# The adaLN shift's row by 16 narrow products and a sum over partitions, a fifth late slot, and another order of splits in the opening

## The edit

- The tile `"b"` is gone from both passes. The shift is held as 32 columns per block of 128 rows: 16 copies of the high part and 16 of the low remainder. One product of these 32 columns with the high part and one with the low part of the other operand, for each of eight blocks, gives 32 rows in PSUM. ScalarE copies them to SBUF, one float32 product with ones sums them over the partitions, and ScalarE takes the result out times 1/16.
- The kv pass has the order 1 to 7, 0, 8, 9 (before: 1 to 6, b, 0, 7, 8, 9). Orders of loads, turns, scalings and splits on all engines follow it.
- At the start TensorE does 24 transposes of the identity into an unused bank (`keep_busy`).
- The second half of the kv weights is split before or between the activations it meets, and two of the context's masks change places.
- A fifth late slot lies over the memory of the own tile and is filled after unit 12. In the tail ScalarE makes the high part of piece 6 before it goes on to head 1.

```diff
-SLOTS = 9
-LATE_FROM = {4: 4, 7: 4, 5: 8, 8: 8}
+SLOTS = 10
+LATE_FROM = {9: 2, 4: 4, 7: 4, 5: 8, 8: 8}
...
-KV_SEQ = [1, 2, 3, 4, 5, 6, "b", 0, 7, 8, 9]
+
+KV_SEQ = [1, 2, 3, 4, 5, 6, 7, 0, 8, 9]
 NI = len(KV_SEQ)
-I_SHIFT, I_OWN = KV_SEQ.index("b"), KV_SEQ.index(0)
-X_SEQ = [t for t in KV_SEQ if t != "b"]
+I_SHIFT, I_OWN = 6, KV_SEQ.index(0)
+X_SEQ = KV_SEQ
...
-SC_SEQ = [1, "b"] + [t for t in range(2, T)]
+SC_SEQ = list(range(1, T))
...
-X_LOTS = (slice(0, 7), slice(7, 9), slice(9, 10))
+X_LOTS = (slice(0, 8), slice(8, 9), slice(9, 10))
 COLS = 32
+
+TWINS = COLS // 2
...
+        with ExitStack() as a:
+            late_own = raw_lo(a, "w9", [P, HALF])
...
-        w, ada_w = {}, []
+        w, ada_w = {9: (None, late_own[1], late_own[0])}, []
...
+            shift_cols = sb(m, "shift_cols", [P, KT, COLS], F32R)
...
+        def shift_twins():
+            return col[:, 1, :].unsqueeze(2).to_broadcast([P, KT, TWINS])
...
+                if SLOT[n] == 9 and PREV[n] is None:
+                    wait_used(sp, N_RG + 2 * RG_SIDES - 1)
+                elif SLOT[n] in LATE_FROM and PREV[n] is None:
...
+            load_x(7)
             load_w(N_RQ)
-            load_x(7)
...
+                if m == T + LATE_FROM[9]:
+                    load_w(N_WV)
...
+            def high_shift():
+                act.wait_ge(cols_out, 4)
+                act.copy(shift_cols[:, :, 0:TWINS], shift_twins()).then_inc(h_hi, 1)
+
+            def shift_sums_out(dst, bank, no):
+                act.wait_ge(kv_done, no)
+                act.copy(dst[0:COLS, :], ps[0:COLS, bank, :]).then_inc(kv_out, 1)
+
+            def shift_total_out(dst, bank, no):
+                act.wait_ge(kv_done, no)
+                act.activation(dst[:], ps[:, bank, :], ACT.Copy, scale=1.0 / TWINS).then_inc(kv_out, 1)
...
+            mask_slot(mask_of(XT), XT - 1)
             for i in range(2):
+                hi_kvw(N_KV + 1, i)
                 high_x(i, 1)
-            for half in range(2):
-                hi_kvw(N_KV + 1, half)
-            mask_ctx(0)
+            mask_slot(mask_b[:, 1, :], XT - 1 + CT)
...
+            high_late(6)
             squares_y(1)
             root_y(1)
             high_y(0)
-            high_late(6, 7, 8)
+            high_late(7, 8)
...
+            def low_shift():
+                dve.wait_ge(h_hi, SHIFT_SPLIT)
+                dve.tensor_tensor(shift_cols[:, :, TWINS:COLS], shift_twins(), shift_cols[:, :, 0:TWINS].bitcast(F32),
+                                  ALU.subtract).then_inc(h_lo, 1)
...
-            for i in range(2):
-                raw_x(i, 1)
-            for i in range(2):
-                low_x(i, 1)
-            for half in range(2):
-                lo_kvw(N_KV + 1, half)
+            raw_x(0, 1)
+            lo_kvw(N_KV + 1, 0)
+            low_x(0, 1)
+            raw_x(1, 1)
+            lo_kvw(N_KV + 1, 1)
+            low_x(1, 1)
...
+            def keep_busy(n):
+
+                turn([ps[:, 5, 0:P]] * n, [ident[:]] * n)
...
+                    if m == 0 and k == 3:
+                        keep_busy(8)
...
+            def shift_sums(bank, mov):
+
+                terms = [(k, part) for k in range(KT) for part in range(2)]
+                for k, part in terms:
+                    ins = pe.matmul(ps[0:COLS, bank, :], shift_cols[:, k, :], mov(k)[part],
+                                    start=(k, part) == terms[0], stop=(k, part) == terms[-1])
+                ins.then_inc(kv_done, 1)
+
+            def shift_total(bank, sums_of, no):
+
+                pe.wait_ge(kv_out, no)
+                pe.wait_ge(zeroed, 6)
+                pe.matmul(ps[:, bank, :], ones[0:COLS, :], sums_of[0:COLS, :], start=True, stop=True).then_inc(kv_done, 1)
...
             turn_x(0)
             ada_rows(0)
+            keep_busy(6)
             ada_cols(0)
+            keep_busy(6)
             turn_x(1)
+            keep_busy(4)
...
+            kv_rows_out(4)
+            squares(7)
+            high_shift()
+            root(0)
+            high_x(6)
+            hi_w(N_RQ)
+            kv_rows_out(5)
+            c_row(0)
+            c_row(1)
+            shift_sums_out(bkv, 0, SHIFT_SUMS)
+            high_x(7)
...
+                if o == 4:
+                    shift_total_out(bq, 3, QUERY_SHIFT_TOTAL)
                 high_sc(o)
                 if o == 3:
-                    squares_k(0)
-                    hi_w(N_AQ)
-                elif o == 4:
-                    act.wait_ge(sc_done, UNIT_OF["b"] + 1)
-                    act.copy(bq[:], ps[:, 4 + UNIT_OF["b"] % 4, :]).then_inc(bq_out, 1)
+                    shift_sums_out(bq, 2, QUERY_SHIFT_SUMS)
...
                     spread_c(0)
                     spread_c(1)
+                    pe.wait_ge(h_raw, raw_no(6))
+                    pe.wait_ge(h_lo, SHIFT_SPLIT)
+                    shift_sums(0, lambda k: piece(N_KV + k // 4, k % 4))
...
                 elif i == 6:
                     spread_c(2)
                     spread_c(3)
+                    shift_total(1, bkv, SHIFT_SUMS)
...
             scores(1, range(2, RH))
+            shift_sums(2, lambda k: both(qp, lambda v: v[:, k, :]))
             for o in range(2, NU):
                 scores(o)
...
                 scores(o)
-                if o in (5, 6):
+                if o == 2:
+                    shift_total(3, bq, QUERY_SHIFT_SUMS)
+                if o in (4, 5):
                     for kh in range(2):
-                        project(N_AQ + 2 * (o - 5) + kh, o - 5, own)
+                        project(N_AQ + 2 * (o - 4) + kh, o - 4, own)
```

More of the change, by code:

```diff
@@ L354, in w_in_of @@
         def w_in_of(n):
-            return w_in[6 if SLOT[n] == 8 else SLOT[n]]
+            return ada_in[0] if SLOT[n] == 9 else w_in[6 if SLOT[n] == 8 else SLOT[n]]
         def loads_of(n):
-            return LOAD_NO[n] + (2 if SLOT[n] == 8 else 1)
+            return LOAD_NO[n] + (2 if SLOT[n] in (8, 9) else 1)
         def w_high(n):
@@ L408, in build_program @@
             sem(n) for n in ("x_squared", "x_ms", "x_rms", "x_scaled", "c_ready", "x_turned", "h_raw", "h_hi", "h_lo", "c_raw"))
-        cT_spilled, cT_in, sc_hi, sc_lo, bq_out, p_added, p_scaled, p_summed, sum_out = (
-            sem(n) for n in ("cT_spilled", "cT_in", "sc_hi", "sc_lo", "bq_out", "p_added", "p_scaled", "p_summed", "sum_out"))
+        cT_spilled, cT_in, sc_hi, sc_lo, p_added, p_scaled, p_summed, sum_out = (
+            sem(n) for n in ("cT_spilled", "cT_in", "sc_hi", "sc_lo", "p_added", "p_scaled", "p_summed", "sum_out"))
         rq_out, rq_turned, rqT_hi, rqT_lo, qn_done, qn_out, qn_turned, qp_hi, qp_lo = (
@@ L460, in no_of, with raw_no, kv_no, unit_bank @@
         def no_of(i, half=0):
+            return raw_no(i, half) + (i >= I_SHIFT)
+        def raw_no(i, half=0):
             return 1 + i + 2 * half if i < 2 else i + 3
[L464 to L470, removed]
+        SHIFT_SPLIT = raw_no(I_SHIFT)
+        SHIFT_SUMS, SHIFT_TOTAL = I_SHIFT + 1, I_SHIFT + 3
+        QUERY_SHIFT_SUMS, QUERY_SHIFT_TOTAL = NI + 3, NI + 4
+        def kv_no(i):
+            return i + 1 + (i >= I_SHIFT) + (i > I_SHIFT)
+        def unit_bank(o):
+            return 4 + (o + 1) % 4
         def loop_memory_free(eng):
@@ L652, in _ @@
                     load_w(SIDE_AT[m] + 3)
-            for n in range(N_WV, NS):
+                if m == T + LATE_FROM[9]:
+                    load_w(N_WV)
+            for n in range(N_WV + 1, NS):
                 load_w(n)
-                if n == N_WV + 6:
-                    sp.wait_ge(op_unit, UNITS)
-                    sp.dma_start(x_own[:], tokens[0]).then_inc(x_own_in, 16)
+            sp.wait_ge(op_unit, UNITS)
+            sp.dma_start(x_own[:], tokens[0]).then_inc(x_own_in, 16)
             for ch in range(2):
@@ L672, in _ @@
             pool.memset(b_shift[:], 0.0).then_inc(zeroed, 1)
+            pool.memset(ones[:], 1.0).then_inc(zeroed, 1)
             def lo_w(n):
@@ L722, in _ @@
             add_scores(1)
-            pool.memset(ones[:], 1.0).then_inc(zeroed, 1)
             add_scores(2)
@@ L833, in high_x @@
                 t = KV_SEQ[i]
-                if t == "b":
-                    act.wait_ge(cols_out, 4)
-                elif t < XT:
+                if t < XT:
                     act.wait_ge(h_raw, raw_no(i, half or 0))
                 else:
-                    act.wait_ge(x_turned, turns(i))
-                if KV_SEQ[i] != 0 and i >= 2:
-                    act.wait_ge(kv_done, max(m for m in range(i) if m % 2 == i % 2 and m != I_OWN) + 1)
+                    act.wait_ge(x_turned, i + 1)
+                if t != 0 and i >= 2:
+                    act.wait_ge(kv_done, kv_no(max(m for m in range(i) if m % 2 == i % 2 and m != I_OWN)))
                 ks = slice(0, KT) if half is None else slice(4 * half, 4 * half + 4)
-                src = spread_col(1) if t == "b" else raw_of[t][:, ks, :] if t < XT else turned_x(i)
```

(134 more changed lines are left out.)

19 lines of the change are left out of this document (9 added, 10 removed).

## The program it belongs to

```python
shift, scale, gate = adaln_params(c, w_ada, b_ada)
hx = rms_norm(x, norm_w) * (1 + scale[:, None]) + shift[:, None]
hc = rms_norm(ctx, norm_w) * (1 + scale_c) + shift_c
px = hx @ w_in
```

## The kernel as it stood

| what | before |
|---|---|
| median of 3 runs | 458.27 us (457.6 to 458.53) |
| profiled execution, its own time | 458.17 us |
| span of its slowest core (core 6) | 456.4 us |
| spans of the 8 cores | 451.6 to 456.4 us |
| mean granted TensorE clock, all cores | 0.994 to 1.000 |
| TensorE matmul busy | 423.5 us, 93% |
| VectorE busy | 301.8 us, 66% |
| ScalarE busy | 283.7 us, 62% |
| GpSimd busy | 166.6 us, 37% |

### One profiled run, no edit

One profiled execution on the slowest core, in us unless ns is written; L12 is line 12 of the kernel. 1 busy time (PEld: TensorE's weight loads), 2 busy tenths in 40 slices (PEclk: granted clock), 3 DMA queues, 4 the chain that ended last, 5 costly groups with the idle time before them and its releaser, 6 DMA issues.

```text
span 456.4 us, 5349 instructions; the slowest of 8 cores (451.6 to 456.4 us)
## 1 busy us (share of the span) xinstructions
PE 423.5 (93%) x2070; PEld 336.7 (74%) x2070; DVE 301.8 (66%) x299; ACT 283.7 (62%) x391; POOL 166.6 (37%) x109
## 2 busy tenths in 40 slices
PE   1787999999989999999988999899999999999986
PEld 1246777778869888887867986686888888868764
DVE  0345553789884299479767544479765655998985
ACT  2456997467564584461789945779735650977650
POOL 2000002172697339336045710449658690000000
PEclk9998999999999999999999999999999999999999
DMA  7989555045757103512683564584475576999931
GB/s 187 344 263 349 170 199 199 31 137 230 257 216 243 54 0 111 203 55 64 221 307 105 180 219 176 206 277 161 147 233 171 148 291 205 318 341 337 352 152 46
DMA packets 18191, 90.21 MB, mean 198 GB/s; under 512 B 2411, under 2 KB 3947, under 8 KB 9206
## 3 DMA queue, kind: packets, MB, share of 16 engines
q1 hardware_dynamic: 16992, 89.08, 56.8%
q10 hardware_dynamic: 1174, 0.79, 0.7%
HBM read 87.24 MB, written 2.62 MB: 197 GB/s over the span
## 4 chain that ended last, share of the span: by engine, by line
PE 66%; DVE 14%; ACT 10%; DMA 5%; issue 4%; SPq 0%; ACTq 0%; DVEq 0%
PE ps L1702 48%; PE ps L2045 11%; DMA w_raw<-stream_dram 5%; DVE w_lo L1215 5%; PE ps L1714 4%; ACT w_hi L771 4%; PE ps L1753 1%; DVE p_lo L1596 1%; ACT soft L1066 1%; DVE own_raw L1283 1%; DVE w_lo L1221 1%; DVE opT_raw L1575 1%; DVE opT_raw L1566 1%; DVE xs L1285 1%; ACT v_hi L1060 0%
## 5 line engine op out<-in xcount | busy, mean ns | idle before, releaser
L771 ACT CAST w_hi<-w_raw 128x2048 fp32r<-128x2048 f32 x56 | 106.4, 1910 | 14.5 <-PE ps L1702 7.4
L1215 DVE TENSOR_TENSOR w_lo<-w_raw,w_hi 128x2048 fp32r<-128x2048 f32 x43 | 108.3, 2538 | 7.4 <-ACT w_hi L771 7.3
L678 POOL TENSOR_TENSOR w_lo<-w_raw,w_hi 128x2048 fp32r<-128x2048 f32 x13 | 62.1, 4776 | 124.3 <-ACT w_hi L771 124.3
L1702 PE MATMUL ps<-w_hi,own_hi 128*128 128x512 f32 x120 | 48.7, 406 | 3.0 <-DVE w_lo L1215 1.4
L1702 PE MATMUL ps<-w_lo,own_hi 128*128 128x512 f32 x120 | 46.9, 391 | 0.0
L1702 PE MATMUL ps<-w_hi,own_lo 128*128 128x512 f32 x120 | 46.8, 390 | 0.0
L754 POOL TENSOR_TENSOR hn_lo<-hn_raw,hn_hi 128x512 fp32r<-128x512 f32 x20 | 33.6, 1700 | 24.8 <-ACT hn_hi L1131 24.8
L1702 PE MATMUL ps<-w_hi,hx_hi 128*128 128x512 f32 x80 | 34.2, 427 | 3.7 <-DVE w_lo L1221 2.3
L1702 PE MATMUL ps<-w_hi,hx_lo 128*128 128x512 f32 x80 | 32.9, 412 | 0.0
L1702 PE MATMUL ps<-w_lo,hx_hi 128*128 128x512 f32 x80 | 32.7, 409 | 0.0
L1702 PE MATMUL ps<-qp_hi,hx_hi 128*128 128x512 f32 (+1 forms) x88 | 32.6, 371 | 0.0
(11 more groups left out here) (254 smaller groups left out, 988.3 us busy)
## 6 DMA issues: line engine op xcount, KB each, us to landing
w_raw<-stream_dram SPq DMA_DIRECT2D x62, 1024.0 KB, 6.8
ada<-ada_dram SPq DMA_DIRECT2D x8, 1024.0 KB, 18.1
xh<-tokens_dram SPq DMA_DIRECT2D x10, 512.0 KB, 6.5
hn_raw<-tokens_dram SPq DMA_DIRECT2D x16, 256.0 KB, 3.6
c_rows<-xh SPq DMA_DIRECT2D x2, 512.0 KB, 3.5
cT_rows<-xh SPq DMA_DIRECT2D x2, 512.0 KB, 4.6
xs<-cT_rows SPq DMA_DIRECT2D x2, 512.0 KB, 4.6
hn_raw<-c_rows SPq DMA_DIRECT2D x4, 256.0 KB, 5.8
```

The lines of the kernel that those rows point to most:

```text
L678: pool.tensor_tensor(w[SLOT[n]][1][:], w_raw(n), w_high(n).bitcast(F32), ALU.subtract).then_inc(w_lo_pool, 1)
L771: act.copy(w_high(n), w_raw(n)).then_inc(w_hi, 1)
L1215: dve.tensor_tensor(w[SLOT[n]][1][:], w_raw(n), w_high(n).bitcast(F32), ALU.subtract).then_inc(w_lo_dve, 1)
L1702: ins = pe.matmul(out, stat[a], mov[b], start=start and k == 0 and i == 0, stop=stop and k == len(terms) - 1 and i == 2)
```

## Measured

New time over old: 1.0038, so close to no change.

The changed kernel takes 459.56 us (median of 21 runs) against 458.27 us before (21 runs). The ratio of the two is 1.0038, with a 95% interval of 1.0024 to 1.0052: slower by about 1.75 us, beyond the interval. (In some runs part of the cores are held at a granted clock of 0.81 for some 160 us: such runs are in no ratio, such cores in no mean span, and no stage is read where it holds; since every run of the first four experiments' kernels has such cores, their whole times decide nothing.) Over the 20 other runs the mean span of the eight cores is 454.6 us and the slowest core's is 457.8 us. For the 16 runs of the kernel before that count, made beside the later experiments, these are 454.1 and 456.4 us. So the average core lost 0.6 us and the slowest one 1.4 us.

What follows compares the result with a forecast made beforehand. The prediction took TensorE to bound the kernel where the change acts. Savings of 1.9 (narrow products), 2.3 (opening) and 1.0 us (tail) summed to 5.2 us, giving 453.1 us, range 449.6 to 457.4 us.

Steps and rivals of the forecast that it cites:

- Narrow products: In kv pass and scores, 16 products and a sum replace the shift's 5.50 us tile: 1.9 us saved in all.
- Opening: At the start, added identity turns fill TensorE's idle stretches and lift its clock: 2.3 us saved, of at most 4.5.
- Tail: After 400 us, one 1 MB piece fetched earlier removes 3.1 us of transfers; busy VectorE allows only about 1.0 us.
- what bounds the kernel: Where the change acts, TensorE's products carry the path; one removed counts in full unless another engine is late.
- the way to the other side: In the kv pass, TensorE waits some 5 us for the own tile's path over VectorE: 460.5 us; slower's chance 0.11.

Runs made afterwards that it cites:

- the first four experiments' kernels: Changed kernel with query's remainders first (479.77 us), also tile 8's remainder first (476.12), GpSimd's piece cut short (485.66), or 24 turns filling the stand (477.25).
- the later experiments: Kernel before with new opening and late slot: whole tile 0.9941, narrow products 1.0003; changed kernel with tile 9 turned early: 1.0062, all against the kernel before.

## Afterwards

### Why the prediction was wrong

Predicted were 453.1 us (range 449.6 to 457.4) and a gain; measured were 459.56 us, 0.38% slower with an interval of 0.24 to 0.52%. Point by point:

- Narrow products. The step said that 16 products take 3.67 us and the sum over partitions 0.86 us, and that this saves 0.97 us in each of two places. Measured were 3.72 and 1.06 us, so the sum was priced 0.2 us too low. With these products added to a kernel in the old order of tiles the stretch with the kv pass became 0.7 us shorter (61.7 to 61.0 us), and in the changed kernel the scores' stage became 0.5 us shorter (78.8 to 78.3 us): 1.2 us of the 1.9. The saving hangs on where the sum over partitions stands. In that kernel in the old order ScalarE waited 5.0 us for it, TensorE then stood for 2.9 us, and the scores' stage became 3.4 us longer (78.8 to 82.2 us).
- Opening. The step expected 2.3 us of at most 4.5 from a higher clock and an earlier start. The eight cores' mean was 1.9 us earlier after six tiles, in one pair of executions; two kernels with this opening in the old order had 1.2 and 3.3 us. The low clock at 36 to 44 us, on six of eight cores before, is gone on all; between 20 and 29 us three of eight cores still show 3.4 to 6.8 us of it. How much of the gain is the clock and how much the order of splits was not separated.
- Tail. One megabyte fetched early was priced at 1.0 us and gave 1.0 us (63.1 to 62.1 us), in each of the three kernels in which I compared it.
- What failed is the sentence on what bounds the kernel: that the path runs over TensorE's products and that a product removed there counts in full. The sum had no term for the new order of tiles, and its cost stood only as the way to the other side, with a stand of 5 us for the own tile's path and a chance of 0.11 for all slower outcomes. That case came, with other operations behind it. Tile 7 took the place of the shift's tile ahead of the own tile, and it no longer covers the time between the own tile and the query-key products. TensorE stood for 1.7 us at 100 us and 3.0 us at 120 us, both times for VectorE, and then ran 3.4 us at half clock on seven of eight cores. It was not own_raw, the operation that the prediction named, but VectorE's fixes, held by GpSimd, and the remainders behind them.

The main cause of the measured outcome is the new order of tiles. With the same narrow products, the same opening and the same late slot, but tile 7 after the own tile as before, the stretch from the first spread of c to the scores takes 61.0 us; in the new order it takes 65.5 us. These 4.5 us are more than all gains together (1.9 in the opening, 0.7 and 0.5 for the products, 1.0 in the tail, 4.1 us), and the difference of 0.4 us is what the average core lost in this pair of executions. With the opening and the late slot alone, on the old order and with the whole tile, the kernel was 2.7 us faster than before (ratio 0.9941, 0.9919 to 0.9963). The whole times of the two kernels with narrow products do not show the 4.5 us: the one in the old order took 458.4 us and the changed one 459.8 us (means of the runs of the ratios), since the former lost the 3.4 us in the scores that the latter did not. So the price of the order rests on the stages of the traces.

Why the order costs that much was followed in layers. With the query's remainders put ahead of the fixes in VectorE's order, TensorE's stand of 3.0 us went and one of 2.7 us for the next weight piece came. With GpSimd's operation cut short (the kernel leaves out most of the low remainder of one weight piece), VectorE's held 4.46 us became 0.47 us, and the path went through a weight load of 9.49 us. With context tile 9 turned before the products of tile 8, VectorE waited itself and the path went through a load of 11.18 us. In all three, the time from the own tile to the scores stayed between 52.0 and 52.9 us, where the changed kernel has 51.7 and the kernel before, with one tile more to multiply, 52.3. So the tile that was taken out of this stretch had been free cover for VectorE's queue and for the loads. Moving it ahead made the time from the first spread of c to the own tile 4.4 us longer (9.4 to 13.8 us: its own 5.46 us more, 0.7 us less for the shift, and 0.4 us less between them), and gave back 0.6 us after it. That the loads are the next bound is read from the chains of two of the kernels; no run made a load start earlier. With TensorE's stand of 3.0 us filled by 24 turns of the identity, the clock did not fall and the average core was 1.1 us faster than in the changed kernel, so about 1 us of the 4.5 is the low clock.

The Trainium skill, in "SBUF — State Buffer", section "Who interferes with whom", says that a VectorE instruction with two SBUF inputs contends with a GpSimd instruction that reads SBUF, and that the one that is issued first blocks the other. The traces agree: VectorE's operation took 0.47 us alone and 4.46 us beside GpSimd's of 4.60 us, which had begun 0.42 us earlier. That hold did not set the time here, since with it removed the scores began no sooner.

Open stays what part of the difference between the average core (+0.6 us over all runs that count) and the slowest one (+1.4 us by the spans) comes from the opening, whose length differs by core from 71.9 to 74.5 us in the profiled execution. No run separated the added turns from the new order of splits.

### What to carry to other kernels

Before a block of TensorE work is moved or removed, list what the other engines and the loads do under its cover; a busy TensorE may be as long as the queue beside it, and its products then cost nothing there. When a stand is removed, look at the next marker downstream and not at the stand: three kernels here removed a stand of 3.0 us and the scores began no sooner. Change an order and a method in separate kernels: here the method saved 0.7 us in the kv pass, or lost 3.4 us in the scores when a step of it stood late in ScalarE's order, and the order of tiles that came with it cost 4.5 us.

### What the runs showed of the hardware

- An operation of VectorE on 128x12 numbers took 4.21 us while GpSimd worked on two SBUF operands (0.16 us otherwise), about as long as one on 128x256 numbers in the same place (4.46 us, 0.47 us otherwise). So even a small step in such a place can hold the queue.
- A stand of 3.0 us on TensorE was followed by 3.4 us at half clock on seven of eight cores, and a stand of 1.7 us, 20 us earlier, by none. With 24 transposes of the identity in the longer stand, the clock stayed at its higher level on the four cores read. In another kernel a stand of 2.9 us on all eight cores was followed by 3.4 us at half clock on three of them, so the length of the stand alone does not say whether the clock falls.
- A product with 32 columns held in the array took as long as one with 128, when 512 columns move through: 3.72 us for 16 and 5.46 us for 24, so 0.23 us each.
